# Inverse roots of the norms in one ScalarE function with its table loaded ahead, in place of ln and exp

## The chip, the cores and the metric

The kernel runs on 1 core of a Trainium2 chip. Time is the device time of one execution, in microseconds (us), as the median of several runs. TensorE (PE) does matmuls, PEld is its weight loading, ScalarE (ACT) evaluates functions, VectorE (DVE) and GpSimd (POOL) do elementwise work, and SyncE (SP) issues most of the transfers (DMAs).

## The reference

Two blocks run on 256 tokens of width 1024, and the output of the first is the input of the second. The first block has two layers (differential attention with a context, then a short convolution, each followed by a gated feed-forward); the second has one layer (a state-space branch and a pooling branch, then 64 experts of which each token takes 8).

```python
def rmsnorm(x, g):
    x32 = x.astype(jnp.float32)
    y = x32 * lax.rsqrt(jnp.mean(x32 * x32, axis=-1, keepdims=True) + RMS_EPS)
    return y.astype(x.dtype) * g
...
h = modulate(rmsnorm(x, norm1_g[i]), sh1, sc1)
...
x = x + g2 * swiglu(modulate(rmsnorm(x, norm2_g[i]), sh2, sc2), ffn_w_in[i], ffn_w_out[i])
...
o = rmsnorm(o, subln_g) * (1.0 - lam_init)
...
y = rmsnorm_2(y.reshape(Bsz, S, SSD_GROUPS, D_SSD // SSD_GROUPS), norm_g.reshape(SSD_GROUPS, -1))
...
return rmsnorm_2(h, final_norm_g)
```

What matters here is the inverse root in `rmsnorm`. It is taken of one value per token in nine places (norms of x, of the context, and of the running x), of one per token and head after attention, and of one per token and group in the second block.

## The kernel before, in words

**Layout.** Tokens lie along the free axis, channels along the 128 partitions: x is `xT`, 8 tiles of 128x256. A matmul with a constant matrix (`ones_d`, 1/1024 everywhere) sums the squares over the channels and gives every partition the mean, so the inverse root is computed on a 128x256 tile in which all partitions hold the same values. The group norm of the second block does this for 8 groups at once (128x2048), the heads' norm after attention for 8 heads (four pairs of 128x512).

**Weights.** Each weight tile (128x1024 floats, or 512) goes through three steps: SyncE loads it into one of four `raw` buffers, ScalarE writes its rounded part (`whi`, L1030), VectorE the remainder (`wlo`, L1378), and TensorE makes three products of it (L553 to L555). ScalarE and VectorE work `AHEAD = 2` tiles ahead of TensorE within a stage and one more at its end; there are four split buffers, so tile n is converted once TensorE has used tile n - 4. Beside the stages VectorE multiplies tiles for later modulation vectors (L1391 on `arena`).

**Order of the work.** Each engine has its own program, written out by hand in the functions `tensor`, `scalar`, `vector`, `gpsimd` and `sync`; an engine runs its instructions in that order and waits on semaphores (`w.wait_ge(*at(...))`). Nothing is reordered between engines' programs. The compiler puts the loads of ScalarE's function tables (`ACT_TABLE_LOAD`) ahead of the activations that need another table than the one last loaded. A load stands ahead of the wait of its activation.

**A norm.** At the end of a stage, ScalarE squares the updated x (`squares`, L1056), TensorE sums the squares with `ones_d` (`mean_part`, L577), VectorE adds eps (`mean_eps`, L1386) and marks `("ve", tag)`. ScalarE then runs `rsqrt` (L1050 to L1054):

```python
w.wait_ge(*at("ve", tag))
act(y, v, ACT.Ln, ("ln", tag))
w.wait_ge(*at("ln", tag))
act(y, y, ACT.Exp, ("y0", tag), scale=-0.5)
```

`act` (L1034) is the helper of almost all activations, so they show line 1034 in the profile. With `("y0", tag)` VectorE makes one Newton step of three operations (`newton`, L1391, L1382, L1391), multiplies x by the result and applies the modulation (`norm_apply`, L1382, L1388), ScalarE and VectorE split the result into `h.hi` and `h.lo`, and the next stage's first matmul waits for the first two tiles of `h`. The nine calls of `rsqrt` have the tags x, c (first block, input and context), n2a, n1b, n2b, fin, n1c, n2c and out.

**Where ScalarE uses which function.** Silu at the start for `cs3`; ln and exp in the norms; exp in attention (first for `lamx`, the exponent of lambda, then for the softmax); Silu in the gates of the feed-forwards; Silu, exp, ln, exp and Silu in the convolution and time-step part of the second block; exp in the state-space units; Silu, then ln and exp in the group norm (`gln`, `gy0`), Sigmoid for the branch gates (stage "gt"), Silu and exp at the experts' start, and Silu for each of 48 expert pairs. Copy and Square need no load of their own.

**The attention loop.** It runs over 16 units of a head and a half of the tokens. In each, TensorE computes two score tiles (L710), VectorE the row maxima (L1564), ScalarE exp; beside it TensorE computes rows of a modulation vector (`unit_rows`, L690), ScalarE copies them and TensorE turns them (`unit_turn`, L698).

Of the kernel before, what the change touches and what calls it, by code (L numbers as in the profile page):

```python
# [34 lines left out]
NPAIR = NB // 2  # L35
# [8 lines left out]
def _layout(table, parts):  # L44
# [17 lines left out]
N_VEC = _layout(VECS, [  # L62
    ("cs3", 24), ("mod0", 32), ("modr0", 32), ("modr1", 48), ("modr2", 48), ("sh_x", 8), ("sh_c", 8),
    ("a_x", 8), ("a_c", 8), ("lam2", 2), ("lamx", 2), ("lamn", 1), ("sub_g", 1), ("stat", 32), ("a2", 8),
    ("a1b", 8), ("a2b", 8), ("a1c", 8), ("a2c", 8), ("A", 32), ("dec", 8),
])


# [172 lines left out]
def program(nc, I, out, known):  # L241
    with ExitStack() as ctx:
# [776 lines left out]
        def scalar(e):  # L1019
# [29 lines left out]

            def rsqrt(tag, v, y):  # L1050
                w.wait_ge(*at("ve", tag))
                act(y, v, ACT.Ln, ("ln", tag))
                w.wait_ge(*at("ln", tag))
                act(y, y, ACT.Exp, ("y0", tag), scale=-0.5)  # L1054

            def squares(name, tag):  # L1056
                def evac(blk):
# [22 lines left out]
            e.dma_start(ctxT, I["ctxT"].rearrange("(k p) t -> p k t", p=P)).then_inc(*mark("s_ctx", ("ctxT",), by=16))  # L1080
            w.wait_ge(*at("small"))
            act(vec("cs3"), small[:, 0:24], ACT.Silu, ("cs3",))

            def early_rows(b):
                w.wait_ge(*at("full", "row", b))
# [85 lines left out]
                act(osq[:, p:p + 2, :], oT[:, p:p + 2, :], ACT.Square, ("osq", p))  # L1171
            for p in range(0, 8, 2):
                w.wait_ge(*at("free", "om", p + 1))
                act(ors[:, p:p + 2, :], osq[:, p:p + 2, :], ACT.Ln, ("oln", p))
            for p in range(0, 8, 2):
                w.wait_ge(*at("oln", p))
                act(ors[:, p:p + 2, :], ors[:, p:p + 2, :], ACT.Exp, ("oy0", p), scale=-0.5)
            for p in range(0, 8, 2):
                w.wait_ge(*at("of", p))
                act(on.hi[:, p:p + 2, :], ors[:, p:p + 2, :], ACT.Copy, ("onhi", p))  # L1180
# [6 lines left out]
            def ffn(layer, mean):  # L1187
                def gate(blk):
                    c, half = divmod(blk, 2)
                    for n in range(2):  # L1190
                        x = 2 * c + n
                        tmp = gate_tmp[x % 4][:, 0:T]
                        if half == 0:
                            w.wait_ge(*at("full", ("in", layer), 2 * blk + n))
                            if x >= 4:
                                w.wait_ge(*at("hid", layer, x - 4))
                            act(tmp, bank(("in", layer), 2 * blk + n)[:, 0:T], ACT.Silu, ("free", ("in", layer), 2 * blk + n))
                        else:
                            w.wait_ge(*at("free", ("in", layer), 2 * blk + n))
                            act(hid.hi[:, x, :], tmp, ACT.Copy, ("hidhi", layer, x))  # L1200
                stage(("in", layer), 2, gate)
                stage(("out", layer), 6, squares(("out", layer), mean))

            rest_of_norm("n2a", h)
# [84 lines left out]
            for q in range(4):  # L1289
                for i in range(2):  # L1290
                    hi_to(STAGE["xp"][2 * q + i] + AHEAD)
                    if q in (1, 3) and i == 0:
                        xp_out(q - 1)
                if q == 0:
                    for n in range(0, 16, 4):
                        act(zs[:, n:n + 4, :], zs[:, n:n + 4, :], ACT.Silu, ("zs", n // 4))
                        w.wait_ge(*at("yz", n // 4))
                        act(ysq[:, n:n + 4, :], yf[:, n:n + 4, :], ACT.Square, ("ysq", n // 4))
                if q == 1:
                    hi_to(STAGE["xp"][4] + AHEAD)  # L1300
                    xp_out(1)
                    w.wait_ge(*at("free", "gm", 7))
                    act(gy_, gv_, ACT.Ln, ("gln",))
                    w.wait_ge(*at("gln"))
                    act(gy_, gy_, ACT.Exp, ("gy0",), scale=-0.5)
                if q >= 2:
                    for n in range(8 * (q - 2), 8 * (q - 2) + 8, 2):
                        w.wait_ge(*at("yn", n + 1))
                        act(yT.hi[:, n:n + 2, :], yf[:, n:n + 2, :], ACT.Copy, ("yThi", n // 2))
            hi_to(STAGE["gt"][0] + AHEAD)  # L1310
            xp_out(3)
            w.wait_ge(*at("yT", 7))
            stage("gt", 2, copies(gts, "gt", ACT.Sigmoid))
            for n in range(8):
                w.wait_ge(*at("free", "pool", n))
                act(mixp.hi[:, n, :], mixf[:, n, :], ACT.Copy, ("mixphi", n))
# [29 lines left out]
            for p in range(NPAIR):  # L1346
                w.wait_ge(*at("full", "pin", p))
                act(sg[p % 2], bank("pin", p)[:, 0:256], ACT.Silu, ("sg", p))
                w.wait_ge(*at("full", "turned", p))
                act(hidT[p % 2], bank("turned", p)[:, 0:256], ACT.Copy, ("hidT", p))  # L1350
                if p // 4 < NPAIR // 4 - 1:
                    gathered(p // 4 + 1, p % 4 * 2)
                    gathered(p // 4 + 1, p % 4 * 2 + 1)
                for n in range(2):
                    w.wait_ge(*at("full", "down", p, n))
                    w.wait_ge(*at("wslot", p))
                    if p >= 2:
                        w.wait_ge(*at("scattered", p - 2))
                    act(y[p % 2][0][:, n * 512:(n + 1) * 512], bank("down", p, n)[:, :], ACT.Copy, ("yhi", p, n), scale=wslot[p % 2])
# [690 lines left out]
```

## Time and profile before

| | |
|---|---|
| median of 3 runs | 2085.45 us (2083.17 to 2085.92) |
| the profiled execution's own time | 2083.33 us |
| its span, first to last instruction | 2081.3 us |
| TensorE, matmuls | 1924.4 us busy (92%) |
| TensorE, weight loads (beside the matmuls) | 1464.8 us (70%) |
| VectorE | 1092.6 us (52%) |
| ScalarE | 770.3 us (37%) |
| GpSimd | 39.8 us (2%) |
| mean granted clock of TensorE | 0.960 |
| HBM, mean over the span | 261 GB/s |

Busy shares are means over stages with different limits. The span is 2.0 us shorter than the execution's time. The chain that ended last goes back from the last instruction to what released each one. In the timeline a row gives start and duration in us, the engine, the line, the operation, out and in with their shapes, and in brackets how long the engine was idle before and what ended this. PEclk is TensorE's granted clock as a share of full speed, 1.00 for 2.4 GHz and 0.50 for 1.2 GHz.

### The profile page before, as it was taken

How to read it: one execution, taken by the hardware profiler on the slowest of the kernel's cores; microseconds unless marked ns; L12 is line 12 of the kernel's file. 1: busy time of each engine (PE TensorE's matmuls, PEld its weight loads, DVE VectorE, ACT ScalarE, POOL GpSimd, SP SyncE). 2: the span in 40 equal slices, each digit the busy share in tenths (PEclk: the TensorE clock that was granted, in tenths of full speed). 3: DMA queues.
4: the chain of work that ended last, by engine and by line, in shares of the span. 5: the costliest groups of instructions: out<-in, count | busy, mean ns of one | idle time of the engine just before them, and what ended most of it. 6: DMA issues, size and time to landing. Idle time of an engine off the chain costs nothing.

```text
span 2081.3 us, 30735 instructions
## 1 busy us (share of the span) xinstructions
PE 1924.4 (92%) x12790; PEld 1464.8 (70%) x12790; DVE 1092.6 (52%) x2161; ACT 770.3 (37%) x1236; POOL 39.8 (2%) x56
## 2 busy tenths in 40 slices
PE   7799969999898999799887998799999999999997
PEld 3797559999898999698776998745454545454543
DVE  0855588877887886698556556512222222122213
ACT  2434544443445443565444534222222222222212
POOL 0000000000000000000003300000000000000000
PEclk9999989999899999899888999799999999999999
DMA  7446346878676877253212556278787877878782
GB/s 259 168 162 236 134 162 212 263 255 267 218 234 202 265 257 243 85 192 117 82 64 79 169 179 226 94 308 327 279 340 304 355 304 313 324 284 364 293 331 81
DMA packets 90282, 469.93 MB, mean 226 GB/s; under 512 B 9760, under 2 KB 12960, under 8 KB 71712
## 3 DMA queue, kind: packets, MB, share of 16 engines
q1 hardware_dynamic: 87776, 464.95, 61.9%
q10 hardware_dynamic: 2368, 3.02, 0.4%
q8 instruction: 101, 1.65, 0.3%
q14 instruction: 37, 0.30, 0.0%
HBM read 542.38 MB, written 1.05 MB: 261 GB/s over the span
## 4 chain that ended last, share of the span: by engine, by line
PE 86%; DVE 8%; ACT 4%; issue 1%; DMA 0%; POOL 0%; ACTq 0%; DVEq 0%; POOLq 0%
PE bank L959 16%; PE bank L553 14%; PE bank L554 13%; PE bank L555 13%; PE bank L982 8%; PE bank L991 5%; PE bank L947 4%; DVE arena L1391 2%; PE bank L620 1%; PE bank L690 1%; DVE wlo L1378 1%; PE bank L786 1%; ACT L1034 1%; DVE arena L1382 1%; DVE nsq L1382 1%
## 5 line engine op out<-in xcount | busy, mean ns | idle before, releaser
L553 PE MATMUL bank<-low,whi 128*128 128x256 f32 (+1 forms) x1664 | 490.1, 295 | 55.0 <-DVE low L1382 31.7
L555 PE MATMUL bank<-low,wlo 128*128 128x256 f32 (+1 forms) x1664 | 484.2, 291 | 0.0
L1378 DVE TENSOR_TENSOR wlo<-raw,whi 128x1024 fp32r<-128x1024 f32 x310 | 374.1, 1218 | 168.9 <-ACT whi L1030 168.5
L554 PE MATMUL bank<-low,whi 128*128 128x256 f32 x1536 | 440.8, 287 | 0.0
L1030 ACT ACTIVATE whi<-raw 128x1024 fp32r<-128x1024 f32 x310 | 321.2, 1044 | 245.0 <-PE bank L555 242.8
L553 PEld LDWEIGHTS bank<-low,whi 128*128 128x128 f32 x1664 | 326.9, 196 | 60.8 <-issue 40.0
L555 PEld LDWEIGHTS bank<-low,wlo 128*128 128x128 f32 x1664 | 326.1, 196 | 2.5
L554 PEld LDWEIGHTS bank<-low,whi 128*128 128x128 f32 x1536 | 301.7, 196 | 0.0
L1034 ACT ACTIVATE work<-bank 128x256 f32<-128x256 f32 (+1 forms) x231 | 94.5, 412 | 528.8 <-PE bank L959 296.2
L554 PE MATMUL bank<-top,whi 128*128 128x256 f32 (+1 forms) x800 | 234.8, 293 | 0.0
L553 PE MATMUL bank<-top,whi 128*128 128x256 f32 x672 | 194.7, 290 | 15.5 <-DVE top L1382 15.5
L555 PE MATMUL bank<-top,wlo 128*128 128x256 f32 x672 | 190.9, 284 | 0.0
L1382 DVE TENSOR_TENSOR work<-bank,work 128x256 f32<-128x256 f32 (+1 forms) x94 | 37.8, 422 | 291.4 <-ACT work L1034 287.8
L1391 DVE SCALAR_TENSOR_TENSOR top<-bank,vecs,top 128x512 fp32r<-128x512 f32 x96 | 72.1, 751 | 168.5 <-ACT top L1034 168.5
L554 PEld LDWEIGHTS bank<-top,whi 128*128 128x128 f32 x800 | 154.9, 194 | 2.8
L553 PEld LDWEIGHTS bank<-top,whi 128*128 128x128 f32 x672 | 129.9, 193 | 16.1 <-DVE top L1382 15.8
L555 PEld LDWEIGHTS bank<-top,wlo 128*128 128x128 f32 x672 | 129.9, 193 | 0.0
L991 PEld LDWEIGHTS bank<-top 128*128 128x128 f32 x768 | 94.4, 190 | 39.6 <-issue 38.1
L1391 DVE SCALAR_TENSOR_TENSOR arena<-raw,vecs,arena 128x256 f32<-128x256 f32 x288 | 121.7, 480 | 0.0
L1034 ACT ACTIVATE top<-bank,vecs 128x512 fp32r<-128x512 f32 x96 | 66.0, 687 | 114.0 <-PE bank L982 114.0
L991 PE MATMUL bank<-top 128*128 128x256 f32 x768 | 104.6, 289 | 0.4 <-DVE top L1391 0.4
L947 PE MATMUL bank<-top 128*128 128x512 f32 x384 | 102.2, 410 | 1.9 <-DVE top L1382 1.9
(262 smaller groups left out, 2777.5 us busy)
## 6 DMA issues: line engine op xcount, KB each, us to landing
raw<-in_tiles SPq DMA_DIRECT2D x302, 512.0 KB, 4.2
arena<-in_exp_in SPq DMA_DIRECT2D x48, 2048.0 KB
raw<-in_raw_tiles SPq DMA_DIRECT2D x98, 512.0 KB, 4.4
arena<-in_exp_down SPq DMA_DIRECT2D x48, 1024.0 KB
raw<-in_exp_in SPq DMA_DIRECT2D x24, 2048.0 KB, 7.8
split_f<-in_exp_in SPq DMA_DIRECT2D x24, 2048.0 KB
raw<-in_exp_down SPq DMA_DIRECT2D x24, 1024.0 KB, 7.9
nsq<-in_exp_down SPq DMA_DIRECT2D x24, 1024.0 KB
```

The lines of the kernel that those rows point to most:

```text
L553: e.matmul(o, ah, bh, start=first, stop=False)
L554: e.matmul(o, ah, bl, start=False, stop=False)
L555: return e.matmul(o, al, bh, start=False, stop=last)
L947: ins = e.matmul(o[:, :], utok[part][:, m, k * P:(k + 1) * P], sel[j % 2][:, m, :], start=m + part == 0, stop=m + part == 2)
L959: ins = e.matmul(o[i * CAP:(i + 1) * CAP, :], xs[p // 4 % 2][:, k, c:c + CAP], slot_in[(2 * p + i) % RING][:, k, :], start=k == 0, stop=k ...
L982: ins = e.matmul(o[i * CAP:(i + 1) * CAP, :], hidT[p % 2][:, j * P + i * CAP:j * P + (i + 1) * CAP], slot_down[(2 * p + i) % RING][:, j, n ...
L991: ins = e.matmul(acc[n], y[p % 2][part][:, n * P:(n + 1) * P], selT[p % 2], start=False, stop=p == NPAIR - 1 and part == 1, skip_group_che ...
L1030: e.activation(w_split(n)[0], w_raw(n), ACT.Copy).then_inc(*mark("s_whi", ("hi", n)))
L1034: return e.activation(dst, src, f, **kw).then_inc(*mark("s_act", *keys))
L1378: e.tensor_tensor(lo, w_raw(n), hi.bitcast(F32), ALU.subtract).then_inc(*mark("s_wlo", ("lo", n)))
L1382: e.tensor_tensor(dst, a, b, op).then_inc(*mark("s_dve", *keys))
L1391: e.scalar_tensor_tensor(out=dst, in0=a, scalar=s, in1=b, op0=op0, op1=op1).then_inc(*mark("s_dve", *keys))
```

## The change

In `rsqrt`, in the heads' norm and in the group norm, ln and exp (with scale -0.5) are replaced by one activation, `Abs_reciprocal_sqrt`. The Newton step on VectorE stays. A new helper `load_rsqrt` runs that function on one column (`ones_1`, 128x1) into an unused vector `warm`; nobody reads it, but the compiler puts the table's load ahead of it. It is called in five places: after `cs3` at the start, between the stages "in" and "out" of the two feed-forwards, after stage "gt", and in the last expert pair between Silu and the copy of the turned hidden tile.

```diff
-    ("a1b", 8), ("a2b", 8), ("a1c", 8), ("a2c", 8), ("A", 32), ("dec", 8),
+    ("a1b", 8), ("a2b", 8), ("a1c", 8), ("a2c", 8), ("A", 32), ("dec", 8), ("warm", 1),
...
             def rsqrt(tag, v, y):
                 w.wait_ge(*at("ve", tag))
-                act(y, v, ACT.Ln, ("ln", tag))
-                w.wait_ge(*at("ln", tag))
-                act(y, y, ACT.Exp, ("y0", tag), scale=-0.5)
+                act(y, v, ACT.Abs_reciprocal_sqrt, ("y0", tag))
+
+            def load_rsqrt():
+
+                e.activation(vec("warm"), ones_1[:, 0:1], ACT.Abs_reciprocal_sqrt)
...
             act(vec("cs3"), small[:, 0:24], ACT.Silu, ("cs3",))
+            w.wait_ge(*at("ones", 1.0))
+            load_rsqrt()
...
                 w.wait_ge(*at("free", "om", p + 1))
-                act(ors[:, p:p + 2, :], osq[:, p:p + 2, :], ACT.Ln, ("oln", p))
-            for p in range(0, 8, 2):
-                w.wait_ge(*at("oln", p))
-                act(ors[:, p:p + 2, :], ors[:, p:p + 2, :], ACT.Exp, ("oy0", p), scale=-0.5)
+                act(ors[:, p:p + 2, :], osq[:, p:p + 2, :], ACT.Abs_reciprocal_sqrt, ("oy0", p))
...
                 stage(("in", layer), 2, gate)
+                load_rsqrt()
                 stage(("out", layer), 6, squares(("out", layer), mean))
...
                     w.wait_ge(*at("free", "gm", 7))
-                    act(gy_, gv_, ACT.Ln, ("gln",))
-                    w.wait_ge(*at("gln"))
-                    act(gy_, gy_, ACT.Exp, ("gy0",), scale=-0.5)
+                    act(gy_, gv_, ACT.Abs_reciprocal_sqrt, ("gy0",))
...
             stage("gt", 2, copies(gts, "gt", ACT.Sigmoid))
+            load_rsqrt()
...
                 act(sg[p % 2], bank("pin", p)[:, 0:256], ACT.Silu, ("sg", p))
+                if p == NPAIR - 1:
+                    load_rsqrt()
                 w.wait_ge(*at("full", "turned", p))
```

ScalarE's program has 36 table loads before and 22 now; the programs of the other engines keep their instructions in their order. Three places on ScalarE show the pieces. The first is norm n2a, between the squares of the last two tiles of x (`nsq<-xT`) and the copies that round the normed x (`low<-nsq`); `nr` is the inverse root:

```order
 L1030 ACTIVATE whi<-raw 128x1024 x2
 L1034 ACTIVATE nsq<-xT 128x256 x2
-L1034 ACT_TABLE_LOAD
-L1034 ACTIVATE nr<-nsq 128x256
-L1034 ACT_TABLE_LOAD
-L1034 ACTIVATE nr<-nr 128x256
+L1034 ACTIVATE nr<-nsq 128x256
 L1034 ACTIVATE low<-nsq 128x512 x4
```

Both loads and the second activation are gone here; the table is still the one of the heads' norm. The second place is the start of attention, between the last copies of v (`arena<-bank`) and the first softmax (`work,vecs<-bank,vecs`); `vecs<-vecs 128x2` is the exp of lambda:

```order
 L1030 ACTIVATE whi<-raw 128x1024 x2
 L1034 ACTIVATE arena<-bank 128x256 x4
+L1034 ACT_TABLE_LOAD
 L1034 ACTIVATE vecs<-vecs 128x2
 L1034 ACTIVATE work,vecs<-bank,vecs 128x512 x2
```

A load now stands ahead of lambda's exp, which before found exp's table still there from norm c. The third place is the last expert pair and the norm "out" behind it; the first of the two `work<-bank` is the pair's Silu, the second the copy of the turned hidden tile:

```order
-L1034 ACTIVATE work<-bank 128x256 x2
+L1034 ACTIVATE work<-bank 128x256
+L1056 ACT_TABLE_LOAD
+L1056 ACTIVATE vecs<-ones 128x1
+L1034 ACTIVATE work<-bank 128x256
 L1034 ACTIVATE top<-bank,vecs 128x512 x2
 L1034 ACTIVATE nsq<-xT 128x256 x8
-L1034 ACT_TABLE_LOAD
-L1034 ACTIVATE nr<-nsq 128x256
-L1034 ACT_TABLE_LOAD
-L1034 ACTIVATE nr<-nr 128x256
+L1034 ACTIVATE nr<-nsq 128x256
```

The load has moved from behind the squares to between the two activations of the pair; L1056 is the activation in `load_rsqrt`.

## Rows read from the trace of the kernel before

**Rows 1.** the page, the chain that ended last, shares of the span by engine

```profile
PE 86%; DVE 8%; ACT 4%; issue 1%; DMA 0%; POOL 0%; ACTq 0%; DVEq 0%; POOLq 0%
```

**Rows 2.** groups by line on ScalarE, kept apart by form (busy us, mean ns; idle before)

```profile
L1034 ACT ACT_TABLE_LOAD x36 | 46.2, 1283 | 4.7 <-issue 4.1
```

**Rows 3.** timeline, norm n2a (start us, us, engine line op; in brackets the idle before)

```profile
307.77 1.28 ACT L1034 ACT_TABLE_LOAD   x1
308.58 0.42 DVE L1386 TENSOR_SCALAR nsq<-bank 128x256 f32<-128x256 f32 x1 [1.28 <-PE bank L577]
309.06 0.42 ACT L1034 ACTIVATE nr<-nsq 128x256 f32<-128x256 f32 x1
309.49 1.28 ACT L1034 ACT_TABLE_LOAD   x1
310.79 0.42 ACT L1034 ACTIVATE nr<-nr 128x256 f32<-128x256 f32 x1
311.24 0.43 DVE L1391 SCALAR_TENSOR_TENSOR nsq<-nsq,nr 128x256 f32<-128x256 f32 x1 [2.23 <-ACT nr L1034]
...
316.20 0.55 PE L553 MATMUL bank<-low,whi 128*128 128x256 f32 x1 [7.66 <-DVE low L1382]
```

**Rows 4.** timeline of ScalarE, the last of the seven norms

```profile
2070.14 0.42 ACT L1034 ACTIVATE nr<-nsq 128x256 f32<-128x256 f32 x1 [0.23 <-DVE nsq L1386]
...
2071.87 0.42 ACT L1034 ACTIVATE nr<-nr 128x256 f32<-128x256 f32 x1
```

**Rows 5.** timeline, the heads' norm between attention and da_wo

```profile
259.19 3.45 DVE L1386 TENSOR_SCALAR arena<-bank 128x256 f32<-128x256 f32 x8 [4.50 <-PE bank L732]
...
261.27 2.19 ACT L1034 ACTIVATE arena<-arena 128x512 f32<-128x512 f32 x4
263.48 1.28 ACT L1034 ACT_TABLE_LOAD   x1
...
265.43 0.69 DVE L1391 SCALAR_TENSOR_TENSOR arena<-arena 128x512 f32<-128x512 f32 x1 [2.79 <-ACT arena L1034]
```

**Rows 6.** timeline, the group norm of the second block

```profile
1116.50 1.92 ACT L1034 ACTIVATE arena<-top 128x2048 f32<-128x2048 f32 x1 [2.65 <-DVE top L1386]
...
1119.73 1.92 ACT L1034 ACTIVATE arena<-arena 128x2048 f32<-128x2048 f32 x1
...
1121.68 2.29 DVE L1391 SCALAR_TENSOR_TENSOR arena<-top,arena 128x2048 f32<-128x2048 f32 x1 [5.21 <-ACT arena L1034]
...
1130.03 0.55 PE L553 MATMUL bank<-low,whi 128*128 128x256 f32 x1 [8.28 <-DVE wlo L1378]
```

**Rows 7.** timeline of VectorE, norm x: its result, and its first use

```profile
31.05 0.43 DVE L1391 SCALAR_TENSOR_TENSOR nr<-nsq,nr 128x256 f32<-128x256 f32 x1
...
54.49 0.69 DVE L1382 TENSOR_TENSOR nsq<-xT,nr 128x512 f32<-128x512 f32 x1
```

**Rows 8.** timeline, start of the attention loop

```profile
180.33 0.20 ACT L1034 ACTIVATE vecs<-vecs 128x2 f32<-128x2 f32 x1
...
181.72 0.69 DVE L1564 TENSOR_REDUCE vecs<-bank 128x1 f32<-128x512 f32 x1 [0.81 <-PE bank L710]
...
184.97 0.61 PE L698 MATMUL bank<-ones,top 65*128 65x1 f32 x4
```

**Rows 9.** timeline of ScalarE, first tiles of stage out, layer 0

```profile
453.07 1.06 ACT L1030 ACTIVATE whi<-raw 128x1024 fp32r<-128x1024 f32 x1 [0.87 <-PE bank L555]
```

**Rows 10.** timeline of ScalarE, last expert pair

```profile
2058.02 0.38 ACT L1034 ACTIVATE work<-bank 128x256 f32<-128x256 f32 x1 [2.15 <-PE bank L971]
```

**Rows 11.** stretches: us; busy of PE, PEld, DVE, ACT, POOL; PEclk; DMA share; GB/s

```profile
316.20:320.00 3.80, 3.54 (x15) 3.24 (x16) 3.73 (x8) 1.19 (x3) 0.00 (x0) 0.50 0.02 4
528.75:535.00 6.25, 5.99 (x27) 5.69 (x27) 5.69 (x12) 2.27 (x4) 0.00 (x0) 0.50 0.00 0
...
850.30:856.00 5.70, 5.70 (x14) 4.47 (x15) 3.27 (x9) 3.56 (x8) 0.00 (x0) 0.50 0.00 0
```

**Rows 12.** timeline of TensorE, the mean of norm n1c

```profile
850.26 6.56 PE L577 MATMUL bank<-nsq,ones_d 128*128 128x256 f32 x16 [5.75 <-ACT nsq L1034]
```

## Prediction, made before the change was run

> **What bounds the kernel now.** First the page. Of the chain that ended last, TensorE has 86%, VectorE 8%, ScalarE 4% and transfers 0% [rows 1]. So the kernel is a long run of matmuls with stalls between them, and an edit on ScalarE can give only what ScalarE has in those stalls. Second, ScalarE's groups by line: 36 table loads of 1283 ns, 46.2 us in all [rows 2], of which this change takes away 14. Busy time is not path, though: 14 x 1.283 = 18.0 us is not yet the gain. Third, the timeline of a norm, n2a [rows 3]. The reader should see four steps there. The first load (307.77 to 309.05) runs while VectorE adds eps (308.58 to 309.00), so it costs nothing. Then ln ends at 309.48, the second load runs from 309.49 to 310.77, exp from 310.79 to 311.21, and VectorE starts Newton's step at 311.24. TensorE has stood 7.66 us when it starts again, at 316.20. So the second load and the exp lie in the open, and nothing else runs under them.
>
> **The change, part by part.**
>
> *Seven norms on the path (n2a, n1b, n2b, fin, n1c, n2c, out).* One activation of 128x256 stays, at 0.42 us as ln has it now; I take this price because ln and exp of the same size have it both. The second load and the second activation go. From ln's start to exp's start is 310.79 - 309.06 = 1.73 us [rows 3], and the same 1.73 in the last of the seven [rows 4]. 7 x 1.73 = 12.1 us. What is late next is Newton's step, then the scaling on VectorE, as now; they move up whole, since they wait for this value alone.
>
> *The heads' norm.* Now the four ln run from 261.27, the load from 263.48, and VectorE starts Newton at 265.43 [rows 5]. Afterwards the first pair's root is ready about 0.6 us after 261.27, at 261.9. But VectorE is busy with its eight eps additions until 259.19 + 3.45 = 262.64, so this wait takes over: Newton starts at 262.67. Gain 265.43 - 262.67 = 2.76 us. The later pairs stay ahead of VectorE: ScalarE makes all four in 2.19 us, and VectorE's Newton on one pair is three operations of some 0.69 us and a scaling.
>
> *The group norm.* Here ln and exp are 1.92 us each. From ln's start to exp's start is 1119.73 - 1116.50 = 3.23 us, then VectorE takes over at 1121.68 and TensorE, which waits for a weight tile queued on VectorE behind Newton's step, starts at 1130.03 after 8.28 us [rows 6]. ScalarE's conversion of that tile also stands behind the exp and moves up as far. Gain 3.23 us.
>
> *Norms x and c.* No gain: the inverse root of x is finished at 31.5, and its first use is at 54.49 [rows 7], behind the modulation rows. c follows the same pattern.
>
> *The load that is new in the open.* Attention's first exp (of lambda) now finds exp's table from norm c; afterwards a load stands ahead of it. Lambda's exp moves from 180.33 to about 181.74, 1.41 us later. VectorE was ready for its first row maximum 0.58 us after lambda's exp began (181.72 less its wait of 0.81 is 180.91), so it will be at 182.32, 0.6 us later than it starts now. Behind it are queued the softmax on ScalarE and its copy of the unit rows, which TensorE turns from 184.97 on [rows 8]; I can find no slack there. I take 0.6 us; the ends are 0 (if the loop catches up) and 1.4 (if all of it passes).
>
> *The five loads ahead.* Each costs 1.28 us and a one-column activation, priced at the 0.20 us of a two-column one [rows 8]: 1.48 us. At the start ScalarE waits for TensorE anyway. In the two stages "out" the load delays tile conversions; the idle time there is 0.87 us before the next tile [rows 9], so conversion slips by 0.6 us, but that tile is converted three tiles ahead of TensorE, which covers it. If that cover were gone, it would cost 0.6 us twice. After the gates, the copies wait for the pool branch, whose result is wanted only after br_ssd. In the last expert pair ScalarE stands 2.15 us before the copy that follows [rows 10], and 1.48 fits in. I cost all five at nothing.
>
> *TensorE's clock.* Behind a stall the granted clock is 0.50, the lower level of 1.2 GHz, and the stretch until it rises took from 3.80 to 6.25 us in the six restarts that I read [rows 11]. Half of it is lost. Where the rise falls in the changed kernel I can't say. If all six were like the shortest against a middle of 5.0, that would be 6 x 1.2 / 2 = 3.6 us less; like the longest, 3.8 us more. I take 0 and keep both ends.
>
> *Sum.* 12.1 + 2.76 + 3.23 - 0.6 = 17.5 us. The profiled execution took 2083.33 us: 2065.8. The median of the three runs is 2085.45, and from there it is 2068.0. The three differ by 2.75 us, more than one term here, so I take the middle, **2067.0 us**, 17.5 below 2084.5. Ends: 3.6 less with the clock and 0.6 less if attention loses nothing, 3.8 more with the clock and 0.8 more in attention, from either basis: 2061.6 to 2072.6. A measurement of this kernel can tell some 0.2%, 4.2 us, from no change.
>
> **A rule against the rows.** In the rows an activation starts 0.01 to 0.02 us after its load ends (exp 310.79 after 310.77, ln 309.06 after 309.05), so a switch costs the 1.28 us of its load [rows 3]. The Trainium skill (ScalarE: Activation LUTs, What ACT_TABLE_LOAD costs) puts 1380 ns of drain on top, 2.66 us for a switch. The trace does not agree: no such pause stands on either side of these loads.
>
> **Rivals.**
> 1. *Only the seven norms give it.* The heads' norm and the group norm end in work queued on VectorE, and tile splits behind them may set the restart. For it: TensorE waits for a tile split there, not for the norm [rows 6]. Against: the split itself stands behind Newton's step. Then 12.1 - 0.6 = 11.5 us: 2073.0.
> 2. *The clock stays up.* Shorter stalls might not let it fall. A restart at the upper level saves half of 3.80 to 6.25 us, 1.9 to 3.1; two of them give about 2062, four 2057. Against: TensorE stood only 5.75 us before the mean of n1c [rows 12], and the granted clock behind it was 0.50 as well [rows 11]; 7.66 less 1.73 leaves 5.9.
> 3. *Tiles come too late.* If transfers set the restart, the stall only changes its name: 2084.5, no change. Against: around the restarts the DMA share is 0.02 and 0.00 [rows 11], so the ring is full and its queue stands.
> 4. *The new function is slow, and it is slower than before.* The trace has no row of it. Per 256 columns an excess e would cost 7e in the seven norms, 2e in the heads' first pair and 8e in the group norm, 17e together. It decides from 17e = 17.5, e = 1.03, that is 1.45 us in place of 0.42, three and a half times ln. At four times, e = 1.26, 21.4 - 17.5 = 3.9 us slower: 2088.4. Against: ln and exp, two unlike functions, have one price to the hundredth [rows 3].
> 5. *A switch costs more than its load's row.* With a hidden pause p beside each load, the nine loads taken off the path give 9p more and the one in attention takes p back, 8p in all. A pause as long as the load itself would make it 8 x 1.28 = 10.2 us: 2056.8. Against: the largest gap in the rows is 0.02, and 8 x 0.02 = 0.2 us changes nothing. By the drain in the Trainium skill (ScalarE: Activation LUTs, What ACT_TABLE_LOAD costs) it would be 8 x 1.38 = 11.0 us, an estimate: 2056.0.
>
> **How the numbers follow.** Forecast 0.74, rival 1 0.09, rival 2 0.07 (half of it within the range), rival 3 0.04, rival 4 0.03, rival 5 0.03. The range reaches from the clock's lower end to just above rival 1: 2061.5 to 2073.5. Left out are rivals 3, 4, 5 and half of 2, 0.14, and a little of the forecast's tails. Faster by over 0.2%: 0.74 + 0.09 + 0.07 + 0.03 = 0.93; same 0.04; slower 0.03.
>
> **What would show it.** Right: ScalarE has 22 loads; in each of the seven norms VectorE's Newton step starts some 0.5 us after the eps addition ends, and TensorE's stall at n2a is about 5.9 us; the heads' Newton starts on the end of the eighth eps addition; at the group norm the stall is about 5.1 us; TensorE waits about 0.6 us for the unit rows in attention. Wrong: an inverse-root activation that takes more than 0.5 us for 256 columns, a stall that stays at 7.66 us with another releaser, a stage "out" in which TensorE waits for a tile behind the early load, or a gap after each load.

## The result, and the profile after

The changed kernel takes **2068.02 us** (median of 4 runs, 2067.54 to 2068.06) against 2085.68 us for the kernel before (2083.17 to 2086.37), a ratio of 0.9917 with the interval 0.9900 to 0.9934. That is 17.7 us less; the forecast was 2067.0 us, 17.5 us less. The profiled execution took 2068.0 us and its span is 2065.9 us.

The chain that ended last, by engine (the page of the changed kernel): ScalarE's 4% [rows 1] are 3% now.

```profile
PE 87%; DVE 9%; ACT 3%; issue 1%; DMA 0%; POOL 0%; ACTq 0%; DVEq 0%; POOLq 0%
```

ScalarE's groups by line (busy us, mean ns, idle before): 36 loads [rows 2] have become 17 + 5 = 22, and the new function costs 416 ns for 256 columns and 1917 ns for 2048, what ln costs [rows 3, 6].

```profile
L1034 ACT ACT_TABLE_LOAD x17 | 21.8, 1283 | 4.5 <-issue 4.2
L1056 ACT ACT_TABLE_LOAD x5 | 6.4, 1283 | 0.1
L1034 ACT ACTIVATE nr<-nsq 128x256 f32<-128x256 f32 x8 | 3.3, 416 | 14.9 <-DVE nsq L1389 14.9
L1034 ACT ACTIVATE arena<-top 128x2048 f32<-128x2048 f32 x1 | 1.9, 1917 | 3.0 <-DVE top L1389 3.0
```

Timeline of the changed kernel at n2a, the answer to [rows 3]: between eps and Newton's step there is one activation and no load, and TensorE stood 5.91 us where it stood 7.66.

```profile
307.38 0.42 DVE L1389 TENSOR_SCALAR nsq<-bank 128x256 f32<-128x256 f32 x1 [1.28 <-PE bank L577]
307.84 0.42 ACT L1034 ACTIVATE nr<-nsq 128x256 f32<-128x256 f32 x1 [1.29 <-DVE nsq L1389]
308.29 0.43 DVE L1394 SCALAR_TENSOR_TENSOR nsq<-nsq,nr 128x256 f32<-128x256 f32 x1 [0.48 <-ACT nr L1034]
...
313.25 0.55 PE L553 MATMUL bank<-low,whi 128*128 128x256 f32 x1 [5.91 <-DVE low L1385]
```

Timeline at the heads' norm, against [rows 5]. VectorE's Newton step starts as its eight eps additions end, without waiting for ScalarE (264.04, where the last addition ends at 260.68 + 3.45 = 264.13: rows of one engine can overlap a little). One load still stands ahead of the roots, but it runs while VectorE adds.

```profile
260.68 3.45 DVE L1389 TENSOR_SCALAR arena<-bank 128x256 f32<-128x256 f32 x8 [4.50 <-PE bank L732]
...
261.46 1.28 ACT L1034 ACT_TABLE_LOAD   x1
262.75 2.19 ACT L1034 ACTIVATE arena<-arena 128x512 f32<-128x512 f32 x4
264.04 0.68 DVE L1394 SCALAR_TENSOR_TENSOR arena<-arena 128x512 f32<-128x512 f32 x1
...
276.23 0.55 PE L553 MATMUL bank<-top,whi 128*128 128x256 f32 x1 [12.57 <-DVE top L1385]
```

Timeline at the group norm, against [rows 6]: one activation of 1.92 us, VectorE's idle time before Newton falls from 5.21 to 1.98 us, TensorE's from 8.28 to 4.91. The next stall there is longer than before, 5.06 us against 4.54; experiment 2 shows that the change is not what lengthens it.

```profile
1108.02 1.92 ACT L1034 ACTIVATE arena<-top 128x2048 f32<-128x2048 f32 x1 [3.03 <-DVE top L1389]
...
1109.97 2.29 DVE L1394 SCALAR_TENSOR_TENSOR arena<-top,arena 128x2048 f32<-128x2048 f32 x1 [1.98 <-ACT arena L1034]
...
1118.32 0.55 PE L553 MATMUL bank<-low,whi 128*128 128x256 f32 x1 [4.91 <-DVE wlo L1381]
...
1137.21 0.55 PE L553 MATMUL bank<-low,whi 128*128 128x256 f32 x1 [5.06 <-DVE wlo L1381]
```

Timeline at the start of attention, against [rows 8]: exp's load now stands ahead of lambda's exp. In VectorE's queue two small operations on lambda wait for that exp, the first row maximum stands behind them, and TensorE waits 0.52 us for the unit rows.

```profile
181.35 1.28 ACT L1034 ACT_TABLE_LOAD   x1
182.64 0.20 ACT L1034 ACTIVATE vecs<-vecs 128x2 f32<-128x2 f32 x1
...
183.26 0.69 DVE L1567 TENSOR_REDUCE vecs<-bank 128x1 f32<-128x512 f32 x1
...
186.44 0.61 PE L698 MATMUL bank<-ones,top 65*128 65x1 f32 x4 [0.52 <-ACT top L1034]
```

**The balance of the two profiles.** The stalls of n2a, n1b, n2b, the mean of n1c, n1c and n2c are shorter by 1.75, 1.75, 1.76, 1.75, 1.72 and 1.80 us, the last norm by 1.73 (from the eps addition's start to Newton's step 2.64 before, 0.91 after), the heads' norm by 2.89 and the group norm by 3.37 less the 0.52 of its second stall (a new wait of 0.51 us between the two, and 0.54 us less of waiting ahead of them, cancel); attention, from the first score matmul to the first of the heads' means, is 78.56 us in place of 77.97. That makes 12.26 + 2.89 + 2.85 - 0.59 = 17.4 us. The spans differ by 2081.3 - 2065.9 = 15.4. TensorE's clock accounts for the 2 us between, and for 0.8 more, which stays open: its busy time at the lower level, added up over windows of 2 us as (1 - PEclk) x 2 x busy time, is 94.0 us before and 99.5 after. At half the clock (PEclk 0.50 against 1.00) half of that time is lost, so the difference costs 2.8 us. The last column of the table below is this sum. That the medians differ by 17.7 all the same is because the execution profiled before was one of its fastest, 2.4 us under its median.

### The profile page after: what moved, and what is told of

Its sections match the earlier page's. It is cut to its first block, busy times and chain, and to the rows that moved or that the text cites. A ratio compares the mean times of both kernels' runs of the same rounds, so it can differ in the third digit from the quotient of the medians.

```text
span 2065.9 us, 30712 instructions
## 1 busy us (share of the span) xinstructions
PE 1926.3 (93%) x12790; PEld 1466.7 (71%) x12790; DVE 1091.8 (53%) x2161; ACT 746.2 (36%) x1213; POOL 39.9 (2%) x56
## 4 chain that ended last, share of the span: by engine, by line
PE 87%; DVE 9%; ACT 3%; issue 1%; DMA 0%; POOL 0%; ACTq 0%; DVEq 0%; POOLq 0%
PE bank L959 16%; PE bank L553 14%; PE bank L554 14%; PE bank L555 13%; PE bank L982 8%; PE bank L991 5%; PE bank L947 4%; DVE arena L1394 2%; PE bank L620 1%; DVE wlo L1381 1%; PE bank L690 1%; PE bank L786 1%; PE bank L577 1%; DVE arena L1385 1%; DVE nsq L1385 1%
## 5 line engine op out<-in xcount | busy, mean ns | idle before, releaser
L553 PE MATMUL bank<-top,whi 128*128 128x256 f32 x672 | 194.8, 290 | 12.6 <-DVE top L1385 12.6
```

The source lines that it names most:

```text
L553: e.matmul(o, ah, bh, start=first, stop=False)
```

## The experiments

| run | median us (lowest to highest) | span us | stall at n2a us | TensorE busy at the lower level, us |
|---|---|---|---|---|
| before | 2085.68 (2083.17 to 2086.37) | 2081.3 | 7.66 | 94.0 |
| after | 2068.02 (2067.54 to 2068.06) | 2065.9 | 5.91 | 99.5 |
| norms only | 2073.09 (2071.98 to 2074.65) | 2072.2 | 5.93 | 100.1 |
| no loads ahead | 2067.51 (2066.73 to 2067.91) | 2065.3 | 5.91 | 96.6 |
| exp's table ahead | 2065.77 (2065.2 to 2067.04) | 2063.2 | 5.91 | 94.5 |
| a switch in each norm | 2072.8 (2071.04 to 2074.41) | 2072.4 | 7.52 | 87.8 |
| two places | 2075.78 (2074.9 to 2078.47) | 2073.7 | 7.66 | 89.6 |
| 15 matmuls ahead of n2a | 2070.6 (2069.16 to 2073.08) | 2068.3 | 5.91 | 97.7 |
| 30 matmuls ahead of n2a | 2073.89 (2071.96 to 2074.52) | 2072.1 | 5.90 | 98.8 |
| 40 matmuls in five stalls | 2071.48 (2068.65 to 2071.79) | 2069.4 | filled | 80.9 |
| 20 matmuls in five stalls | 2063.42 (2062.62 to 2066.54) | 2061.2 | 1.44 | 81.9 |
| all stalls | 2061.37 (2057.39 to 2066.58) | 2059.6 | 1.44 | 69.0 |
| all but the group norm | 2057.32 (2055.05 to 2064.39) | 2054.7 | 1.44 | 61.6 |
| after, again, beside the last | 2066.61 (2065.64 to 2068.33) | 2063.6 | 5.90 | 93.7 |

The kernel before, run in the same rounds, took 2085.27 us beside experiments 1, 3, 4 and 5, 2084.55 beside experiments 2 and 6 and the 40 matmuls, 2085.58 beside the 20 matmuls and all stalls, and 2084.24 beside the last two. So one or two us between medians of different rounds are not clear of noise, and the parts below are read from the stalls and stretches of the traces.

**1. The norms only.**

```diff
-                act(ors[:, p:p + 2, :], osq[:, p:p + 2, :], ACT.Abs_reciprocal_sqrt, ("oy0", p))
+                act(ors[:, p:p + 2, :], osq[:, p:p + 2, :], ACT.Ln, ("oln", p))
...
-                    act(gy_, gv_, ACT.Abs_reciprocal_sqrt, ("gy0",))
+                    act(gy_, gv_, ACT.Ln, ("gln",))
...
```

> Only the nine norms keep the inverse root in one function; the heads' norm and the group norm go back to ln and exp, with a table load between them. Theory (each of the three places gives its own part): the heads' norm loses 2.89 us again and the group norm 3.37 us, the amounts by which TensorE's stalls there fell, so about 6.2 us above the changed kernel, 2074; TensorE's stalls are 15.4 us at the heads' norm and 8.3 us at the group norm, with the seven norms at 5.9 us as now. Rival (the seven norms alone gave it, the two others end in work queued on VectorE): within 1 us of the changed kernel, 2068.

5.1 us over the changed kernel (6.3 in the spans). Both places lost what they had gained: stalls of 15.45 and 8.12 us, and the norms stay at 5.9. Rival 1, no difference, falls. The timeline of this run at the group norm:

```profile
1110.87 1.92 ACT L1034 ACTIVATE arena<-top 128x2048 f32<-128x2048 f32 x1 [3.03 <-DVE top L1394]
1112.81 1.28 ACT L1034 ACT_TABLE_LOAD   x1
1114.10 1.92 ACT L1034 ACTIVATE arena<-arena 128x2048 f32<-128x2048 f32 x1
...
1124.40 0.55 PE L553 MATMUL bank<-low,whi 128*128 128x256 f32 x1 [8.12 <-DVE wlo L1386]
```

**2. The opposite part: the two places only.**

```diff
-                act(y, v, ACT.Abs_reciprocal_sqrt, ("y0", tag))
+                act(y, v, ACT.Ln, ("ln", tag))
+                w.wait_ge(*at("ln", tag))
+                act(y, y, ACT.Exp, ("y0", tag), scale=-0.5)
```

> The opposite part of the change to the run with the norms only: the nine norms go back to ln and exp, the heads' norm and the group norm keep the one function, the loads ahead stay where they are. Theory (the parts add up): the seven norms' stalls are 7.66 us again, 7 x 1.73 = 12.1 us above the changed kernel, 2080, or 6 us below the kernel before. Rival (the parts share one gain, later work takes back what one of them gives): less than 9 us above the changed kernel, under 2077. The clock may move either by some 3 us.

7.8 us above the changed kernel, which by the number is the rival's side. But the stalls say otherwise: 7.66, 7.66, 7.65, 5.75, 7.63 and 7.69 us, each as in the kernel before. Two things hide the rest of the 12.1. Norm c leaves exp's table behind again, so attention is back at 77.97 us, 0.6 less, which the expectation forgot; and TensorE was busy at the lower level for 89.6 us in place of 99.5, worth 5.0. 12.1 - 0.6 - 5.0 = 6.5, and the spans differ by 7.8; the 1.3 us left are not accounted for. So the parts add up in the stalls, and the end time alone would have misled.

The group norm, which keeps the one function here, shows one thing more. Its stall is 8.28 - 5.05 = 3.23 us shorter than before, just as predicted, and the second one is 4.62 us, not the 5.06 of the changed kernel. Timeline of TensorE in this run:

```profile
1125.30 0.55 PE L553 MATMUL bank<-low,whi 128*128 128x256 f32 x1 [5.05 <-DVE wlo L1383]
1144.20 0.36 PE L553 MATMUL bank<-low,whi 128*128 128x256 f32 x1 [4.62 <-DVE wlo L1383]
```

What differs ahead of these stalls is TensorE's clock in the group's means: PEclk is 0.73 in the kernel before (1105.40 to 1112.80) and in this run (1103.90 to 1111.30), and 0.57 in the changed kernel (1096.50 to 1103.90). In the same stretch of all fourteen traces 0.57 goes with a second stall of 5.06 or 5.07 us and 0.73 with less. Experiment 1, with ln and exp at the group norm, has 0.57 and 5.06 as well. So the longer second stall goes with the clock and does not belong to the change.

**3. No loads ahead.**

```diff
-            w.wait_ge(*at("ones", 1.0))
-            load_rsqrt()
...
-                load_rsqrt()
```

> The five one-column activations that load the inverse root's table ahead are left out; nothing else. Each norm then loads its table when its own activation comes up. Theory (the load runs while ScalarE waits for VectorE's eps addition, as the first of the two loads did in the kernel before, 307.77 to 309.05): stalls of 5.9 us at the norms stay, no difference beyond 0.5 us, 2068. Rival (loading ahead is what takes the load off the path): 1.28 us more at each norm whose table was loaded ahead, n1b, n2b, n1c, n2c and out at the most, 5 x 1.28 = 6.4 us, 2074, and stalls of 7.2 us.

No loss (2067.51). Timeline of this run at n1b: the load stands in the queue ahead of the activation that waits, and starts while VectorE has not yet added eps; the root is 0.07 us behind the addition's end.

```profile
518.48 1.28 ACT L1034 ACT_TABLE_LOAD   x1
519.29 0.42 DVE L1383 TENSOR_SCALAR nsq<-bank 128x256 f32<-128x256 f32 x1 [1.13 <-PE bank L577]
519.78 0.42 ACT L1034 ACTIVATE nr<-nsq 128x256 f32<-128x256 f32 x1
520.23 0.42 DVE L1388 SCALAR_TENSOR_TENSOR nsq<-nsq,nr 128x256 f32<-128x256 f32 x1 [0.51 <-ACT nr L1034]
```

VectorE waits 0.51 us behind ScalarE, with the load ahead 0.48. From the eps addition's start to Newton's step it is 0.90 to 0.97 us in the seven norms of this run, against 0.91 with the loads ahead. So the gain is the second load and the second activation; the part of the change that loads tables ahead is worth 0.06 us in a norm at the most.

**4. Exp's table ahead of attention.**

```diff
+            e.activation(vec("warm"), ones_1[:, 0:1], ACT.Exp)
             stage("v", 2, v_out)
```

> One more one-column activation, an exp, ahead of the first attention projection on ScalarE, so that lambda's exp and the softmax find exp's table. Theory (the load that the change brought into the open costs 0.6 us): 2067.4, no table load within 2 us before lambda's exp, and TensorE's wait for the unit rows (0.52 us behind ScalarE's copy) gone or below 0.1. Rival (the loop catches up): no difference in the stretch from the attention's first matmul to the heads' squares, 77.6 us as now.

2.25 us less. Of these 0.6 are attention, from the first score matmul to the first of the heads' means: 258.26 - 180.29 = 77.97 us here, 259.94 - 181.38 = 78.56 in the changed kernel; in this run lambda's exp starts at 180.13 without a load, and TensorE's wait of 0.52 us for the unit rows is gone. Another 2.5 us is half of the 5.0 us less at the lower level. The two make 3.1, and the spans differ by 2.7. The first two rows are of the changed kernel, the next two of this one, timelines of TensorE.

```profile
181.38 1.13 PE L710 MATMUL bank<-arena 64*128 64x512 f32 x4 [0.47 <-ACT arena L1034]
259.94 2.42 PE L732 MATMUL bank<-arena,ones_h 128*128 128x256 f32 x10 [0.99 <-ACT arena L1034]
```

```profile
180.29 1.13 PE L710 MATMUL bank<-arena 64*128 64x512 f32 x4 [0.47 <-ACT arena L1034]
258.26 3.72 PE L732 MATMUL bank<-arena,ones_h 128*128 128x256 f32 x16 [0.99 <-ACT arena L1034]
```

**5. A switch put into each norm.**

```diff
                 w.wait_ge(*at("ve", tag))
+                if tag not in ("x", "c"):
+                    e.activation(vec("warm")[:, 1:2], v[:, 0:1], ACT.Exp, scale=-1.0)
+                    load_rsqrt()
```

> In each of the seven norms on the path, behind the wait for the eps addition: a one-column exp and a one-column inverse root into a scratch column, and only then the norm's inverse root. Exp's load can run while ScalarE waits; the inverse root's load can't. Theory (a switch costs its load's 1.28 us and no more): 0.20 + 1.28 + 0.20 = 1.68 us and a few hundredths of gaps in each norm, 7 x 1.7 = 11.9 us, 2080; stalls of 7.6 us. Rival (a pause beside each load that its row doesn't show, as long as the load): 7 x (1.7 + 1.28) = 20.9 us, 2089; stalls of 8.9 us.

The stalls are 7.52 us, 1.61 more, close to the 1.7 of the theory and far from 8.9. The timeline shows why: the exp starts 0.02 us after its load ends (308.95 + 1.28 = 310.23), the second load 0.01 after the exp, the next activation 0.01 after that load.

```profile
308.95 1.28 ACT L1053 ACT_TABLE_LOAD   x1
309.77 0.42 DVE L1392 TENSOR_SCALAR nsq<-bank 128x256 f32<-128x256 f32 x1 [1.28 <-PE bank L577]
310.25 0.20 ACT L1053 ACTIVATE vecs<-nsq 128x1 f32<-128x1 f32 x1
310.46 1.28 ACT L1059 ACT_TABLE_LOAD   x1
311.75 0.20 ACT L1059 ACTIVATE vecs<-ones 128x1 f32<-128x1 f32 x1
311.86 0.40 ACT L1034 ACTIVATE nr<-nsq 128x256 f32<-128x256 f32 x1
```

A hidden pause (rival 5) falls. The Trainium skill (ScalarE: Activation LUTs, What ACT_TABLE_LOAD costs) puts some 1380 ns of drain on each switch; no row here shows it. But the time rose by 4.8 us only (6.5 in the spans), where the stalls make 7 x 1.6 = 11.3. The profile shows 87.8 us at the lower level against 99.5; half of this is 5.9, and 11.3 - 5.9 = 5.4. So between two executions the clock can offset half of a change in the stalls. The next runs ask what sets it.

**6. A shift.** 15 or 30 matmuls nobody needs, in the middle of a busy stretch ahead of n2a's mean.

```diff
                 if k == 0:
+                    if tag == "n2a":
+                        o = take(w, "shift", tag)
+                        for i in range(15):
+                            ins = e.matmul(o[:, 0:P], ones_d[:, :], ones_d[:, :], start=True, stop=True)
...
```

> 15 matmuls of 128 columns whose result nobody reads stand ahead of the first squares' mean of n2a, in the middle of a stretch in which TensorE is busy at the upper level of its clock: all that follows comes 15 x 0.12 = 1.8 us later, and nothing else changes. If a restart's stretch at the lower level had the same length wherever the restart falls, the time would be 2068.0 + 1.8 = 2069.8 and every stretch behind n2a would be as long as in the changed kernel to 0.2 us. Theory of the clock's part (how long a restart stays at the lower level depends on when it comes, which a shift of everything changes): restarts differ by over 0.5 us each, and the time departs from 2069.8 by over 1 us.

> The same with 30 matmuls, 3.5 us. Without a part of the clock: 2071.5. Theory of the clock's part: a departure of over 1 us from that in this run or in the one with 15, and the departure is half of the difference in TensorE's busy time at the lower level.

The matmuls took twice what was assumed, 3.3 and 6.7 us (each shows as two rows of 0.112). The times are 2.6 and 5.9 us above the changed kernel: departures of -0.7 and -0.8 us, less than the 1 us of the theory. Taken from the kernel before in the same rounds they are +0.4 and +0.3, so not even their sign is clear. So a shift alone does not show a part of the clock here: this miss stands. Within the profiled executions the second half of the expectation holds: the spans are 2.4 and 6.2 us above the changed kernel's, departures of -0.9 and -0.5, and half of the differences at the lower level (97.7 and 98.8 against 99.5) is -0.9 and -0.4. The changed kernel run once more (below) held 93.7 us at the lower level and not 99.5, and its span was 2.3 us shorter, so executions of one program differ by as much. What makes the level rise sooner in one execution stays open.

**7. Matmuls in the stalls.** 40, then 20, behind the mean of five norms, result unread.

```diff
                 if k == KD - 1:
                     ins.then_inc(*mark("s_matmul", ("full", "ms", tag)))
+                    if tag != "fin":
+                        keep_busy(tag)
+            def keep_busy(tag):
+                o = take(w, "busy", tag)
+                for i in range(40):
+                    ins = e.matmul(o[:, 0:P], ones_d[:, :], ones_d[:, :], start=True, stop=True)
+                ins.then_inc(*mark("s_matmul", ("free", "busy", tag)))
```

> Behind the mean of each of the five norms n2a, n1b, n2b, n1c and n2c TensorE does 40 matmuls of 128 columns whose result nobody reads, some 40 x 0.12 = 4.7 us of the 5.9 us in which it stood; nothing else. The restarts behind these five norms run at granted clocks of 0.55, 0.58, 0.62, 0.50 and 0.67 over the next 6.8, 7.1, 7.6, 6.6 and 5.8 us in the changed kernel's trace; at the upper level all of it would take 6.1 + 5.9 + 5.8 + 6.6 + 3.8 = 28.2 us less half, so 14.1 us less. Theory (the clock falls because TensorE stands; with matmuls in the stall it stays at the upper level): 2068 - 14 = 2054, stalls behind the matmuls of 1.2 us. Rival (it falls all the same): the restarts keep their 0.5 to 0.67 and the time stays at 2068. Worse still, if it falls among the extra matmuls, they take up to 9.4 us in place of 4.7 and each restart comes 3.5 us later: 2085.

With 40 they ran for 9.1 us and past the norm. At each of the five the restart came 8.65 us behind the start of the eps addition (at n2a 307.91 to 316.56), where it is 5.87 in the changed kernel (307.38 to 313.25): 2.8 us late, not the 3.3 named in the next expectation, which compares the bare times. The time is 3.5 us longer in all. But the granted clock did stay up, the first half of the theory. Five delays of 2.8, less five waits of 0.26 behind the restart that are gone, make 12.6 us; 80.9 us at the lower level in place of 99.5 give 9.3 back, and 3.3 are left. The windows behind the restart in this run (length, then busy us of each engine, PEclk, DMA share, GB/s):

```profile
316.50:320.00 3.50, 3.50 (x32) 3.50 (x32) 3.00 (x5) 1.80 (x3) 0.00 (x0) 1.00 0.00 0
320.00:324.00 4.00, 4.00 (x35) 4.00 (x35) 2.61 (x6) 3.46 (x5) 0.00 (x0) 1.00 0.68 188
```

> The same five places as the run with 40 matmuls behind the mean, but 20 each: in that run's trace one matmul of 128 columns shows as two rows of 0.113 us, so 40 took 9.1 us and ran past the norm's end, which made each restart some 3.3 us late. 20 take 4.5 us of the 5.9. Theory (the clock falls because TensorE stands): the restarts stay at the upper level and come no later, 28.2 us less half, 14 less than the changed kernel: 2054. Rival (only a TensorE that is busy right up to the restart keeps the level, and the 1.4 us of standing that are left are enough to lose it): the time stays within 3 us of 2068.

4.6 us less than the changed kernel, a third of the 14. The intervals of the two ratios to before overlap (0.9886 to 0.9917 here, 0.9900 to 0.9934 there), so the traces have to say where it comes from. Windows from 312 to 320, first of the changed kernel, then of this run:

```profile
312.00:314.00 2.00, 0.75 (x3) 0.78 (x4) 1.96 (x5) 0.63 (x1) 0.00 (x0) 0.50 0.00 0
314.00:316.00 2.00, 1.74 (x9) 1.45 (x8) 1.96 (x5) 0.63 (x1) 0.00 (x0) 0.50 0.05 8
316.00:318.00 2.00, 2.00 (x11) 2.00 (x11) 1.75 (x4) 1.51 (x2) 0.00 (x0) 0.50 0.00 0
318.00:320.00 2.00, 2.00 (x14) 2.00 (x13) 1.49 (x3) 0.63 (x2) 0.00 (x0) 0.69 0.00 0
```

```profile
312.00:314.00 2.00, 0.95 (x6) 0.77 (x6) 1.96 (x5) 0.63 (x1) 0.00 (x0) 1.00 0.00 0
314.00:316.00 2.00, 1.09 (x5) 1.09 (x6) 1.96 (x5) 0.63 (x1) 0.00 (x0) 0.69 0.00 0
316.00:318.00 2.00, 2.00 (x11) 2.00 (x11) 1.65 (x4) 1.58 (x2) 0.00 (x0) 0.50 0.00 0
318.00:320.00 2.00, 2.00 (x19) 2.00 (x18) 1.98 (x5) 1.14 (x2) 0.00 (x0) 0.96 0.00 0
```

At n2a's restart TensorE has the upper level now, yet loses it two us later, as at n1b and n2b; at n1c and n2c it keeps it (PEclk 1.00 from 854.30 to 860.30 and from 1287.10 to 1293.10). And the fast start gains little, since TensorE then waits 0.94 us for the second pair of h, which VectorE is still scaling (1.96 of 2.00 us busy), at all five restarts; in the changed kernel this wait is 0.26. The lower level has 99.5 - 81.9 = 17.6 us less, worth 8.8; five waits that are 0.68 longer take 3.4 back. The 5.4 left stand against 4.7 in the spans. So both theories had a part: the level was kept to the restart, and a part of the loss counted in the expectation lay hidden behind VectorE.

**8. The other stalls.** The same helper with its count as an argument: 50 behind the heads' means, 14 ahead of n1c's mean, 18 ahead of a block at the group norm, and exp's table ahead of attention.

```diff
+            keep_busy("heads", 50)
             project("da_wo", on, KD, lambda k: ("on", k // 2 * 2), mean="n2a")
...
+            keep_busy("n1c mean", 14)
...
+                if q == 2:
+                    keep_busy("gm", 18)
```

> The changed kernel with the exp's table loaded ahead of attention, 20 matmuls behind each of the five means, 50 (11.3 us of 12.6) behind the heads' means, 14 (3.2 us) ahead of the mean of n1c and 18 (4.1 us of 4.9) ahead of the third block of the projection in which the group norm's stall lies. Theory: 14 us from the five norms, 0.6 from attention, and half of what the clock loses behind the heads' norm (276 to 282 at about 0.5, 3 us) and the group norm (1118 to 1122, some 1.5 us): 19 us less, 2049. Rival (the extra matmuls at the heads' and the group norm come in the way of work that TensorE had between): no less than the run with the five places alone, 2054.

2061.37 us, short of the theory, and 2 us below the run with the five places, whose range it overlaps. Behind the 18 matmuls at the group norm the next block started without a wait, and later blocks waited 1.03, 1.86 and 3.57 us. In the next run they are taken out, with the changed kernel beside it:

> The run with all stalls, less the 18 matmuls at the group norm. In that run's trace the time from n1c's restart to the last restart around the group norm was 284.4 us (850.68 to 1135.10), against 281.8 in the run with the five places alone (854.30 to 1136.12): they filled no stall there but came in the way. Theory: 2.6 us less than with them, 2059. Rival (that stretch differs by the clock alone): no difference beyond 1 us, 2061.

> The changed kernel itself, on the same chip and in the same rounds as the run beside it, as the basis of that comparison: 2068 within 1 us, stalls of 5.9 us at the norms; if the time depends on where the restarts fall, its own profiled execution can hold some us more or less at the lower level than the 99 us of the first.

2057.32 us (ratio to before 0.9881, interval 0.9864 to 0.9899; 0.992, 0.9906 to 0.9933, for the changed kernel in the same rounds). The stretch from n1c's restart to the last one at the group norm is 280.2 us (849.96 to 1130.17), 4.2 less than with the 18 matmuls. But all of this lies ahead of them. From n1c's restart to the last of the group's means that waits (1.35 us in both) it is 251.36 us with them and 247.14 without; from there to the last restart, 33.06 and 33.07. TensorE's busy time at the lower level ahead of that point is 41.0 and 31.3 us, and half of the difference is 4.9. Timelines of TensorE, with the 18 matmuls and then without:

```profile
1102.04 1.22 PE L841 MATMUL bank<-arena,ones_g 128*128 128x256 f32 x2 [1.35 <-ACT work L1046]
1135.10 0.36 PE L553 MATMUL bank<-low,whi 128*128 128x256 f32 x1 [3.57 <-DVE wlo L1394]
```

```profile
1097.10 1.22 PE L839 MATMUL bank<-arena,ones_g 128*128 128x256 f32 x2 [1.35 <-ACT work L1044]
1130.17 0.36 PE L553 MATMUL bank<-low,whi 128*128 128x256 f32 x1 [4.63 <-DVE wlo L1392]
```

So the 18 matmuls neither cost nor gave anything here, and the theory that they were in the way falls: the stretch differs by the clock, as the rival has it, though by more than its 1 us. Nor do the two runs' times tell the versions apart (2057.39 to 2066.58 with them, 2055.05 to 2064.39 without). The version without them beats both kernels, by 27 and 9 us; its runs spread over 9 us, though. At n2a the level stays at 1.00 throughout in its trace, from 312 to 318:

```profile
312.00:314.00 2.00, 1.06 (x9) 0.86 (x8) 1.96 (x5) 0.63 (x1) 0.00 (x0) 1.00 0.00 0
314.00:316.00 2.00, 2.00 (x20) 2.00 (x19) 1.87 (x5) 1.05 (x2) 0.00 (x0) 1.00 0.00 0
316.00:318.00 2.00, 2.00 (x20) 2.00 (x19) 1.74 (x4) 1.98 (x3) 0.00 (x0) 1.00 0.00 0
```

## Why the prediction was right, point by point

- *Seven norms, 1.73 each.* Measured 1.72 to 1.80 in the stalls and 1.73 in the last norm. Experiment 2 undid them and each stall came back.
- *Heads' norm, 2.76.* 2.89, with the limit that was named: Newton starts on the end of the eighth eps addition (0.09 us ahead of its row's end, where the prediction had it 0.03 behind). Experiment 1 gave it back.
- *Group norm, 3.23.* 3.23 where the clock in the group's means is alike (experiment 2 against the kernel before; 8.12 - 4.91 = 3.21 for experiment 1 against the changed kernel). From before to the changed kernel the stall fell by 3.37 and the second one behind it grew by 0.52, which was not foreseen and goes with the lower clock there.
- *Attention, -0.6.* -0.59, undone by experiment 4 exactly (77.97 or 77.98 us with exp's table there, 78.55 or 78.56 without, in all fourteen traces).
- *Five loads ahead, nothing.* Nothing, by experiment 3, and they give nothing either: without them the loads run under the eps additions.
- *The clock, 0 with ends of 3.6 and 3.8.* In the profiles it took back 2.8 us, inside the ends; between the changed kernel and experiment 5 it went 5.9 us the other way, which is more than the ends allowed. Six restarts are too few for this term. In the 8 us behind each, TensorE's busy time at the lower level is 29.9 us in all before and 31.8 after, which makes 0.9 of the 2.8 us; the rest moved elsewhere, and between n1c's restart and the last one at the group norm it is 41.0 + 6.2 us with the 18 matmuls of experiment 8 and 31.3 + 8.6 without.
- *Rivals.* 1 falls by experiment 1, 4 by the 416 ns, 5 by experiment 5. 2 did not happen (PEclk 0.50 behind n2a's 5.91 us), though experiment 7 shows that the level can be kept by other means. 3 did not: each restart still waits for the norm's result. Its argument was weaker than stated, since the DMA share behind n2c's restart in the kernel before is 0.93 (1301.14 to 1306.00) and not near 0.

So the sum was right because the path terms were, to some 0.4 us each. That the end came within 1 us of the forecast is luck in part: nothing in the prediction fixes the clock's part, which was 2.8 us between the two profiles and 2.9 between two profiled executions of the changed kernel alone.

## What to carry to other kernels

Of a pair of table loads around a wait only the one that the engine cannot run while it waits costs time; count those, by the distance from the first activation's start to the second's, and ask of every function that is dropped who relied on the table it left behind. Check the gain in the stalls of the trace, part by part, before the end time: a clock that falls behind such stalls can move the end by several us in either direction. Before a difference between two versions is put down to an edit, look whether it lies behind the edit or ahead of it, as with the 18 matmuls. Where a short stall can't be removed, unread matmuls that fit inside it can keep the clock up: filling the five norms, the heads' norm and n1c's mean, with exp's table ahead of attention, was worth 9 us between the medians here.

## What the runs showed that was not expected

- The same program's busy time at the lower clock differed by 5.8 us between two profiled executions (99.5 and 93.7), and between variants from 61.6 to 100.1.
- TensorE's clock stayed at the upper level behind a stall in which it worked on unread matmuls (PEclk 1.00 where it was 0.50), and fell after the restart all the same when 1.44 us of standing and 0.94 us of waiting were left in one run (0.50 from 316 to 318), but not in another with the same two waits (1.00). Restarts of one trace differ as well: with 20 matmuls it fell at n2a, n1b and n2b and not at n1c and n2c. What tells these apart is open.
- One f32 matmul of 128 columns shows as two rows of some 0.11 us, so 40 of them took 9.1 us. Assuming one was the mistake in the sizes of experiments 6 and 7.
